# A decoder trunk's MLP: two turns of the second matrix interleaved, relu written in the order of its destination, and a second input pair transposed at once

## The chip, the core and the metric

The kernel runs on one core of a Trainium2 chip. A core has five engines that run their own instruction streams and meet at semaphores: TensorE (PE) multiplies matrices into PSUM, VectorE (DVE), ScalarE (ACT) and GpSimd (POOL) work on elements, and SyncE (SP) mostly starts DMA transfers. The metric is the device time of one execution in microseconds; lower is better.

## The reference

Two decoder layers on 256 positions of 2048 channels, in float32. Each layer has a token mixer (a gated linear recurrence in the first, causal attention in the second) and then an MLP; a layer normalisation of `alpha * x + sublayer(x)` follows each. The change is in the MLP and in the first microseconds:

```python
def _sqrelu_mlp(x, w1, w2):          # w1: 2048 x 8192, w2: 8192 x 2048
    h = jax.nn.relu(x @ w1)
    return (h * h) @ w2

x = _layer_norm(alpha * x + y, ln_g[layer, 0], ln_b[layer, 0])                    # y: the mixer's result
x = _layer_norm(alpha * x + _sqrelu_mlp(x, mlp_w1[layer], mlp_w2[layer]), ...)
```

## The kernel before

**Split numbers.** A product of float32 matrices is made of three products of rounded parts: each weight block is split into a high part `wh` (ACT, line 738) and a low part `wl` = weight minus `wh` (DVE, line 992), and each activation chunk into the two parts `src[:, c, 0, :]` and `src[:, c, 1, :]`. High times both parts and low times high are added in PSUM.

**Turns and blocks.** A weight matrix of 2048 rows is worked through in *turns* of 512 columns, and a turn in 8 *blocks* (`BLOCKS`) of 2 row chunks (`KCH`) of 128 rows. One block is one DMA of 512 KB from SP into one of 4 slots of `wst`, one split on ACT, one on DVE into one of 8 slots of `wh` and `wl`, and 12 matmuls in the MLP (`token_step`, line 422: 2 chunks, 3 products, 2 halves of 128 positions). Blocks are numbered through the whole kernel; `mm_done`, `wl_done` and the others count them. ACT and DVE run up to 7 blocks ahead of TensorE, limited by `mm_done`, and SP 4 ahead of DVE. PSUM has two halves of 4 banks; turns alternate between them, and TensorE waits on `psum_free` before it takes a half again.

**The MLP.** The 8192 hidden columns are done in 4 slabs (`SLABS`) of 2048. A slab is four w1 turns (`xin` times w1, giving the hidden values of 512 columns) and four w2 turns (`hid` times w2, added into `res`). A w1 turn leaves positions on the partitions, and the w2 turn needs hidden columns there. So after each w1 turn: ACT takes the relu out of PSUM into `sqr` (line 927), DVE multiplies it with the PSUM values (line 1322), SP writes it to DRAM in four DMAs (line 313) and reads it back in one in another order (line 318), DVE transposes blocks of 32 x 32 (line 1298), ACT makes the high part of `hid` (line 915) and DVE the low part (line 1304), which raises `pair_ready`. The engines take all this in program order: `squares_hi` on ACT and `with_squares` on DVE stand among the splits of the next turn, behind the one of block 9 on ACT and ahead of that on DVE.

Because the read brings back four neighbouring columns together, `hid` holds the hidden columns in a permuted order, and the w2 rows are loaded in the same order (`"s (p c) n -> p (s c) n"`).

Four columns' worth of chunks of `hid` come from each w1 turn, so blocks 0 to 5 of a w2 turn read what the first three w1 turns left, and blocks 6 and 7 what the fourth left. TensorE waits for it block by block:

```python
for kb in range(BLOCKS):
    pe.wait_ge(pair_ready, ready + (kb + 1))
    pe.wait_ge(wl_done, b + kb + 1)
```

**The start.** The input comes in 8 pairs of chunks. TensorE transposes a pair (`input_pair`, line 470), ACT and DVE split it into `xin`, and the blocks of the first weight matrix (`rg_w_in`) follow. The first block is split in two halves, and pair 1 is transposed between them (`opening`). Pair k+1 is transposed ahead of block k. `keep_warm` multiplies a matrix of constants (line 485); one call of it in the program is two matmul records in the trace.

Of the kernel before, what the change touches and what calls it, by code (L numbers as in the profile page):

```python
# [29 lines left out]
P = 128  # L30
# [4 lines left out]
GROUP = 4  # L35
# [45 lines left out]
Z_DVE = NG + 2  # L81

# [4 lines left out]
def build_trunk(nc, x, ln_g, ln_b, mlp_w1, mlp_w2, rg_w_in, rg_conv_w, rg_conv_b, rg_gate_a_w,  # L87
                rg_gate_a_b, rg_gate_x_w, rg_gate_x_b, rg_lambda, rg_w_out, moba_w_qkv, moba_w_out,
                rope, out):
    with ExitStack() as ctx:  # L90
# [40 lines left out]
        sqr = f2[:, 0:1024].rearrange("p (a n) -> p a n", a=HALVES)  # L131
        quad = f2[:, 1024:2048].rearrange("p (b n) -> p b n", n=P)
# [88 lines left out]
        by_quad = nc.dram_tensor("sq_by_quad", (P, HALVES * COLS), F32, kind="Internal").ap()  # L221

        def banks(half):
            return ps[:, 4 * half:4 * half + 4, :]
# [13 lines left out]
        def _(sp):  # L238
# [66 lines left out]
            def load_mlp(layer, b0, sq0, free):  # L305
                w2 = mlp_w2[layer].rearrange("(s r) n -> s r n", r=D)
                to_quad = by_quad.rearrange("(q t) (a i n) -> i t a q n", q=GROUP, a=HALVES, n=P)

                def squares_out(s, t):

                    sp.wait_ge(psum_free, free + s * (2 * NG) + t + 1)
                    for i in range(GROUP):
                        sp.dma_start(to_quad[i], sqr[i * 32:(i + 1) * 32, :, :].rearrange("t a (q n) -> t a q n", n=P))\  # L313
                          .then_inc(sq_out, 16)

                def squares_back(s, t):
                    sp.wait_ge(sq_out, (sq0 + s * NG + t + 1) * (16 * GROUP))
                    sp.dma_start(quad, by_quad.rearrange("p (b n) -> p b n", n=P)).then_inc(sq_back, 16)

                def load_w2(s, t, b, also={}):  # L320
                    slab = sp.snap(s + 0)
                    col = sp.snap(t * COLS)
                    for kb in range(BLOCKS):
                        if kb in also:
                            also[kb]()
                        src = w2[bass.ds(slab, 1), kb // 2 * COLS:(kb // 2 + 1) * COLS, bass.ds(col, COLS)]
                        src = src.rearrange("s (p c) n -> p (s c) n", c=GROUP)
                        load_block(src[:, kb % 2 * KCH:(kb % 2 + 1) * KCH, :], kb, b + kb)

                with sp.Fori(0, SLABS) as s:  # L330
# [8 lines left out]
                    for t in range(2):  # L339
                        load_w2(s, sp.snap(s * 0 + t), bw + t * BLOCKS, squares(t + 2))  # L340
# [45 lines left out]
        def _(pe):  # L386
# [3 lines left out]
            def turn(src, half, b, ready, between={}, opening=None):  # L390
# [4 lines left out]
                for kb in range(BLOCKS):  # L395
# [3 lines left out]
                    if opening and kb == 0:  # L399
# [242 lines left out]
            def mlp(b0, ready_x, ready_h, free, n):  # L642
# [4 lines left out]

                def w2(s):
                    with pe.Fori(0, NG // 2) as h:
                        token_pair(hid, b0 + NG * BLOCKS + s * SLAB_BLOCKS + h * (2 * BLOCKS),  # L650
                                   ready_h + s * (2 * NG), free + NG + s * (2 * NG) + h * 2)
# [13 lines left out]
                token_pair(hid, out, ready_h + s * (2 * NG), free_out)  # L665
# [65 lines left out]
        def _(act):  # L731
# [180 lines left out]
            def mlp(b0, sq, n):  # L912
# [4 lines left out]
                def w1_turns(s):  # L917
                    for t in range(NG):
# [8 lines left out]
                        act.activation(sqr, banks(t % 2)[:, 0:HALVES, :], ACT.Relu).then_inc(sq_relu, 1)  # L927
# [59 lines left out]
        def _(dve):  # L987
# [306 lines left out]
            def mlp(b0, sq, free, n):  # L1294
                def turn_squares(s, t):

                    dve.wait_ge(sq_back, (sq + s * NG + t + 1) * 16)
                    dve.transpose(sq_t.rearrange("p c (b t) -> p b c t", t=32),  # L1298
                                  quad.rearrange("p b (r c) -> p b c r", c=GROUP)).then_inc(sq_turned, 1)
# [13 lines left out]
                def w1_turns(s):  # L1313
                    for t in range(NG):
# [5 lines left out]
                        dve.wait_ge(sq_relu, sq + s * NG + t + 1)  # L1320

                        dve.tensor_tensor(sqr, sqr, banks(t % 2)[:, 0:HALVES, :], ALU.mult).then_inc(psum_free, 1)  # L1322
                        splits(b, LATE, NEXT)

                def w2_turn(s, t, b):
                    if t == 0:
                        with_squares(s, NG - 1, b)
                    else:
                        splits(b, START, LATE)

                w1_turns(0)
                for t in range(NG):
# [4 lines left out]
                    add_turn(t % 2, b, cols_for(t))  # L1337
                    splits(b, LATE, NEXT)
                with dve.Fori(1, SLABS - 1) as s:
                    w1_turns(s)  # L1340
                    for t in range(NG):
                        b = b0 + NG * BLOCKS + s * SLAB_BLOCKS + t * BLOCKS
                        w2_turn(s, t, b)
                        add_turn(t % 2, b, cols_for(t))
                        splits(b, LATE, NEXT)
                s = SLABS - 1
                w1_turns(s)
                for t in range(NG):
# [6 lines left out]
                    add_turn(t % 2, b, cols_for(t))  # L1355
                    splits(b, LATE, NEXT if t < NG - 2 else NEXT - 1)
# [100 lines left out]
```

## Time and profile before

| | us |
|---|---|
| median of 3 runs | 2109.48 |
| lowest and highest | 2108.84, 2110.66 |
| the profiled execution | 2110.28 |
| its span in the profile | 2108.5 |

The profile is of one execution. Times are in microseconds from the span's start. "PE" rows are matmuls and "PEld" their weight loads, which overlap. Matmuls are pipelined: the next can start before the last has ended, and their ends are modelled. In brackets at the end of a row of the timeline stands how long the engine had been idle, and what ended it.

### The profile page before, as it was taken

How to read it: one execution, taken by the hardware profiler on the slowest of the kernel's cores; microseconds unless marked ns; L12 is line 12 of the kernel's file. 1: busy time of each engine (PE TensorE's matmuls, PEld its weight loads, DVE VectorE, ACT ScalarE, POOL GpSimd, SP SyncE). 2: the span in 40 equal slices, each digit the busy share in tenths (PEclk: the TensorE clock that was granted, in tenths of full speed). 3: DMA queues.
4: the chain of work that ended last, by engine and by line, in shares of the span. 5: the costliest groups of instructions: out<-in, count | busy, mean ns of one | idle time of the engine just before them, and what ended most of it. 6: DMA issues, size and time to landing. Idle time of an engine off the chain costs nothing.

```text
span 2108.5 us, 28846 instructions
## 1 busy us (share of the span) xinstructions
PE 2091.5 (99%) x9914; PEld 1751.4 (83%) x9914; DVE 1316.9 (62%) x1246; ACT 975.1 (46%) x1140; POOL 21.3 (1%) x16
## 2 busy tenths in 40 slices
PE   9999999999999999999999999999999999999999
PEld 7898888888888888888988888888888888878887
DVE  5869666765655565565766666576755645555565
ACT  5596454443443443443644445354434434443442
POOL 0000010000000000000000000010000000000000
PEclk9999999999999999999999999999999999999999
DMA  7665757766766776675554556658766866766773
GB/s 243 190 204 187 238 180 250 248 201 197 242 219 184 242 229 195 204 253 166 190 187 161 164 169 228 201 191 255 233 199 203 256 198 190 250 198 225 241 229 100
DMA packets 249924, 439.68 MB, mean 209 GB/s; under 512 B 15056, under 2 KB 54224, under 8 KB 248816
## 3 DMA queue, kind: packets, MB, share of 16 engines
q1 hardware_dynamic: 248416, 432.79, 64.7%
q10 hardware_dynamic: 1424, 5.77, 0.7%
q8 instruction: 53, 0.87, 0.2%
q14 instruction: 31, 0.25, 0.0%
HBM read 419.63 MB, written 18.87 MB: 208 GB/s over the span
## 4 chain that ended last, share of the span: by engine, by line
PE 88%; DMA 4%; DVE 3%; issue 2%; ACT 2%; SPq 1%; ACTq 0%; DVEq 0%
PE ps L422 68%; PE ps L414 8%; PE ps L411 4%; DMA f<-sq_by_quad 2%; PE ps L707 1%; PE ps L706 1%; PE ps L705 1%; DMA sq_by_quad<-f 1%; DVE wl L992 1%; DVE gate L1066 1%; DMA wst<-in_rg_w_in_dram 1%; SPq L313 1%; ACT wh L738 1%; PE ps L552 1%; DVE f L1322 0%
## 5 line engine op out<-in xcount | busy, mean ns | idle before, releaser
L992 DVE TENSOR_TENSOR wl<-wst,wh 128x1024 fp32r<-128x1024 f32 x743 | 890.7, 1220 | 336.7 <-ACT wh L738 332.1
L738 ACT ACTIVATE wh<-wst 128x1024 fp32r<-128x1024 f32 x743 | 772.0, 1058 | 656.5 <-PE ps L422 416.1
L422 PE MATMUL ps<-wh,hid 128*128 128x512 f32 x2560 | 697.9, 390 | 5.9 <-DVE hid L1304 5.9
L422 PEld LDWEIGHTS ps<-wh,hid 128*128 128x128 f32 x2560 | 479.7, 188 | 107.9 <-issue 6.6
L422 PE MATMUL ps<-wh,xin 128*128 128x512 f32 x2048 | 548.9, 389 | 0.0
L422 PEld LDWEIGHTS ps<-wh,xin 128*128 128x128 f32 x2048 | 384.0, 188 | 79.3
L422 PE MATMUL ps<-wl,hid 128*128 128x512 f32 x1280 | 405.2, 390 | 0.0
L414 PE MATMUL ps<-xin,wh 128*128 128x512 f32 x960 | 332.4, 397 | 1.9 <-DVE wl L992 1.1
L422 PE MATMUL ps<-wl,xin 128*128 128x512 f32 x1024 | 315.2, 389 | 0.0
L422 PEld LDWEIGHTS ps<-wl,hid 128*128 128x128 f32 x1280 | 240.6, 188 | 50.2
L411 PE MATMUL ps<-xin,wl 128*128 128x256 f32 x960 | 257.3, 278 | 0.0
L422 PEld LDWEIGHTS ps<-wl,xin 128*128 128x128 f32 x1024 | 192.2, 188 | 40.0
L414 PEld LDWEIGHTS ps<-xin,wh 128*128 128x128 f32 x960 | 176.5, 189 | 39.1 <-issue 1.5
L411 PEld LDWEIGHTS ps<-xin,wl 128*128 128x128 f32 x960 | 181.0, 189 | 5.5
L1298 DVE STREAM_TRANSPOSE f<-f 128x1024 f32<-128x1024 f32 x32 | 63.9, 1997 | 189.3 <-DMA f<-sq_by_quad 189.3
L915 ACT ACTIVATE hid<-f 128x1024 fp32r<-128x1024 f32 x32 | 34.0, 1063 | 243.8 <-DVE f L1298 243.8
L1182 DVE TENSOR_TENSOR f<-f,ps 128x1024 f32<-128x1024 f32 x36 | 44.0, 1221 | 95.2 <-PE ps L422 95.2
L1322 DVE TENSOR_TENSOR f<-f,ps 128x1024 f32<-128x1024 f32 x32 | 39.1, 1221 | 43.3 <-ACT f L927 43.0
L927 ACT ACTIVATE f<-ps 128x1024 f32<-128x1024 f32 x32 | 32.8, 1026 | 48.9 <-PE ps L422 48.9
L705 PE MATMUL ps<-wh,xin 128*128 128x512 f32 x128 | 50.6, 395 | 0.0
L707 PE MATMUL ps<-wl,xin 128*128 128x512 f32 x128 | 49.8, 389 | 0.0
L706 PE MATMUL ps<-wh,xin 128*128 128x512 f32 x128 | 49.8, 389 | 0.0
(138 smaller groups left out, 835.9 us busy)
## 6 DMA issues: line engine op xcount, KB each, us to landing
wst<-in_mlp_w_dram SPq DMA_DIRECT2D x512, 512.0 KB, 4.1
wst<-in_moba_w_qkv_dram SPq DMA_DIRECT2D x96, 512.0 KB, 4.6
wst<-in_rg_w_in_dram SPq DMA_DIRECT2D x62, 512.0 KB, 4.3
wst<-in_rg_w_out_dram SPq DMA_DIRECT2D x32, 512.0 KB, 4.7
sq_by_quad<-f SPq DMA_DIRECT2D x128, 128.0 KB, 2.9
f<-sq_by_quad SPq DMA_DIRECT2D x32, 512.0 KB, 5.1
wst<-in_moba_w_out_dram SPq DMA_DIRECT2D x32, 512.0 KB, 4.5
f<-in_x_dram SPq DMA_DIRECT2D x8, 256.0 KB, 6.3
```

The source lines that it names most:

```text
L411: mm = pe.matmul(dst[:, n, 0:T], wl[:, s, w], src[:, c, 0, :], start=False, stop=(c == NC - 1))
L414: pe.matmul(dst[:, n, :], wh[:, s, w], src[:, c, :, :], start=(c == 0), stop=False)
L422: return pe.matmul(banks(half)[:, a, :], src[:, c, part, a * P:(a + 1) * P], (wl if low else wh)[:, s, w], start=(c == 0 and part + low == 0),
L705: pe.matmul(X[:, a, :], xin[:, c, 0, tok], wh[:, s, w], start=(c == 0), stop=False)
L706: pe.matmul(X[:, a, :], xin[:, c, 1, tok], wh[:, s, w], start=False, stop=False)
L707: mm = pe.matmul(X[:, a, :], xin[:, c, 0, tok], wl[:, s, w], start=False, stop=(c == NC - 1))
L738: act.activation(wh[:, off % SPLITS, :], wst[:, slot, :], ACT.Copy).then_inc(wh_done, 1)
L915: act.activation(hid[:, t * GROUP:(t + 1) * GROUP, 0, :], sq_t, ACT.Copy).then_inc(sq_hi, 1)
L992: dve.tensor_tensor(wl[:, off % SPLITS, :], wst[:, off % STAGE, :], wh[:, off % SPLITS, :], ALU.subtract).then_inc(wl_done, 1)
L1182: dve.tensor_tensor(res[:, :, cols], res[:, :, cols], banks(half)[:, 0:HALVES, :], ALU.add)\
L1298: dve.transpose(sq_t.rearrange("p c (b t) -> p b c t", t=32), quad.rearrange("p b (r c) -> p b c r", c=GROUP)).then_inc(sq_turned, 1)
L1322: dve.tensor_tensor(sqr, sqr, banks(t % 2)[:, 0:HALVES, :], ALU.mult).then_inc(psum_free, 1)
```

## The change

- In each slab, the first two w2 turns are no longer done one after the other. Their 16 blocks run in the order `W2_ORDER`: blocks 0 to 5 of turn 0, blocks 0 to 5 of turn 1, blocks 6 and 7 of turn 0, blocks 6 and 7 of turn 1. SP loads in that order, TensorE multiplies in that order (`w2_pair`, written out instead of a loop), and DVE adds turn 0 into `res` after the 14th block and turn 1 after the 16th. Turns 2 and 3 stay.
- ACT writes the relu in the order in which it leaves for DRAM, in two activations of 512 columns; DVE squares `sqr` by itself, without PSUM; the DMA writes runs of 256 elements instead of 128, and the DVE transpose reads in a row. `hid` then has its columns in natural order, and w2 is loaded in natural row order.
- At the start, pair 1 is transposed before block 0, not within it, and the first `keep_warm` has 5 matmuls, not 3.

```diff
+HELD = BLOCKS - KCH
+W2_ORDER = [(t, kb) for lo, hi in ((0, HELD), (HELD, BLOCKS)) for t in range(2) for kb in range(lo, hi)]
+W2_DONE = [W2_ORDER.index((t, BLOCKS - 1)) + 1 for t in range(2)]
...
-        sqr = f2[:, 0:1024].rearrange("p (a n) -> p a n", a=HALVES)
-        quad = f2[:, 1024:2048].rearrange("p (b n) -> p b n", n=P)
+        sqr = f2[:, 0:1024].rearrange("p (q n) -> p q n", q=GROUP)
+        quad = f2[:, 1024:2048].rearrange("p (i n) -> p i n", i=GROUP)
...
+        to_quad = by_quad.rearrange("(q t) (i n) -> i t q n", q=GROUP, i=GROUP)
...
-                to_quad = by_quad.rearrange("(q t) (a i n) -> i t a q n", q=GROUP, a=HALVES, n=P)
...
-                        sp.dma_start(to_quad[i], sqr[i * 32:(i + 1) * 32, :, :].rearrange("t a (q n) -> t a q n", n=P))\
-                          .then_inc(sq_out, 16)
+                        sp.dma_start(to_quad[i], sqr[i * 32:(i + 1) * 32, :, :]).then_inc(sq_out, 16)
...
-                def load_w2(s, t, b, also={}):
+                def load_w2(s, t, b):
...
-                        src = w2[bass.ds(slab, 1), kb // 2 * COLS:(kb // 2 + 1) * COLS, bass.ds(col, COLS)]
-                        src = src.rearrange("s (p c) n -> p (s c) n", c=GROUP)
-                        load_block(src[:, kb % 2 * KCH:(kb % 2 + 1) * KCH, :], kb, b + kb)
+                        src = w2[bass.ds(slab, 1), kb * KCH * P:(kb + 1) * KCH * P, bass.ds(col, COLS)]
+                        load_block(src.rearrange("s (k p) n -> p (s k) n", p=P), kb, b + kb)
+
+                def load_w2_pair(s, b, also):
+                    slab = sp.snap(s + 0)
+                    for n, (t, kb) in enumerate(W2_ORDER):
+                        if n in also:
+                            also[n]()
+                        src = w2[bass.ds(slab, 1), kb * KCH * P:(kb + 1) * KCH * P, t * COLS:(t + 1) * COLS]
+                        load_block(src.rearrange("s (k p) n -> p (s k) n", p=P), n, b + n)
...
-                    for t in range(2):
-                        load_w2(s, sp.snap(s * 0 + t), bw + t * BLOCKS, squares(t + 2))
+                    load_w2_pair(s, bw, {**squares(2), **{BLOCKS + n: f for n, f in squares(3).items()}})
...
-                        if opening and c == 1:
-                            opening()
+                        if halved and c == 1:
                             pe.wait_ge(wl_done, 1)
...
-            def token_step(src, half, a, c, part, low):
-                s = c // KCH % SPLITS
+            def token_step(src, half, a, c, part, low, at=None):
+                s = (c // KCH if at is None else at) % SPLITS
...
-            keep_warm(3)
+            keep_warm(5)
             input_pair(0)
             keep_warm(3)
+            input_pair(1)
...
-            turn(xin, 0, B_U, R_X, {**between, BLOCKS - 1: parameters}, opening=lambda: input_pair(1))
+            turn(xin, 0, B_U, R_X, {**between, BLOCKS - 1: parameters}, halved=True)
...
+                def w2_pair(s):
+                    b = b0 + NG * BLOCKS + s * SLAB_BLOCKS
+                    for n, (t, kb) in enumerate(W2_ORDER):
+                        if kb == 0:
+                            pe.wait_ge(psum_free, free + NG + s * (2 * NG) + t - 1)
+                        pe.wait_ge(pair_ready, ready_h + s * (2 * NG) + (kb + 1))
+                        pe.wait_ge(wl_done, b + n + 1)
+                        for c in range(kb * KCH, (kb + 1) * KCH):
+                            for part, low in ((0, 0), (1, 0), (0, 1)):
+                                for a in range(HALVES):
+                                    mm = token_step(hid, t, a, c, part, low, n)
+                        mm.then_inc(mm_done, 1)
...
-                        act.activation(sqr, banks(t % 2)[:, 0:HALVES, :], ACT.Relu).then_inc(sq_relu, 1)
+                        for a in range(HALVES):
+                            by_part = sqr.rearrange("p q (c a r) -> p a c q r", c=GROUP, a=HALVES)[:, a]
+                            by_col = banks(t % 2)[:, a, :].rearrange("p (c q r) -> p c q r", c=GROUP, q=GROUP)
+                            act.activation(by_part, by_col, ACT.Relu).then_inc(sq_relu, 1)
...
-                    dve.transpose(sq_t.rearrange("p c (b t) -> p b c t", t=32),
-                                  quad.rearrange("p b (r c) -> p b c r", c=GROUP)).then_inc(sq_turned, 1)
+                    dve.transpose(sq_t.rearrange("p c (a i t) -> p i (c a) t", a=HALVES, t=32),
+                                  quad.rearrange("p i (b r) -> p i b r", r=32)).then_inc(sq_turned, 1)
...
-                        dve.tensor_tensor(sqr, sqr, banks(t % 2)[:, 0:HALVES, :], ALU.mult).then_inc(psum_free, 1)
+                        dve.tensor_tensor(sqr, sqr, sqr, ALU.mult).then_inc(psum_free, 1)
...
                 def w2_turn(s, t, b):
+                    held = (W2_DONE[0] - BLOCKS, W2_DONE[1] - 2 * BLOCKS)
                     if t == 0:
                         with_squares(s, NG - 1, b)
+                        splits(b, LATE, LATE + held[0])
+                    elif t == 1:
+                        splits(b, LATE + held[0] - BLOCKS, LATE)
                     else:
                         splits(b, START, LATE)
+
+                def add_w2(s, t, b):
+                    add_turn(t % 2, b + (W2_DONE[t] - (t + 1) * BLOCKS if t < 2 else 0), cols_for(t))
+                    if t:
+                        splits(b, LATE, NEXT)
```

## Rows read from the trace of the kernel before

**Rows 1.** The page's busy table, TensorE: busy us, share of span, instructions.

```profile
PE 2091.5 (99%) x9914; PEld 1751.4 (83%) x9914; DVE 1316.9 (62%) x1246; ACT 975.1 (46%) x1140; POOL 21.3 (1%) x16
```

**Rows 2.** Waits over the whole span: who waited for whom, total us, times, longest.

```profile
ACT wh L738 <- PE ps L422: 416.1, 262, 1.9
...
PE ps L422 <- DVE hid L1304: 5.9, 7, 2.1
...
PE ps L517 <- ACT f L803: 0.7, 1, 0.7
```

**Rows 3.** The chain that ended last: start us, us, what.

```profile
745.37 1.04 ACT f L927
...
760.60 1.24 DVE hid L1304
761.95 158.08 PE ps L422 x696
...
1832.02 1.04 ACT f L927
...
1850.38 159.66 PE ps L422 x696
```

**Rows 4.** Timeline of TensorE around the first wait for line 1304: start us, us.

```profile
409.92 1.07 PE L422 MATMUL ps<-wh,hid 128*128 128x512 f32 x4
410.83 0.61 PE L422 MATMUL ps<-wl,hid 128*128 128x512 f32 x2
412.68 1.19 PE L422 MATMUL ps<-wh,hid 128*128 128x512 f32 x4 [1.24 <-DVE hid L1304]
413.71 0.62 PE L422 MATMUL ps<-wl,hid 128*128 128x512 f32 x2
```

**Rows 5.** Windows: busy us of each engine, then granted clock (PEclk), DMA share, GB/s.

```profile
1851.50:1855.00 3.50, 3.50 (x10) 2.74 (x9) 3.32 (x3) 1.32 (x2) 0.00 (x0) 0.51 0.73 238
```

**Rows 6.** Timeline of the first microseconds, SP's issues, TensorE and DVE.

```profile
0.74 1.50 SPq L261 DMA_DIRECT2D f<-in_x_dram  x3
...
4.74 1.12 PE L470 MATMUL ps<-ident,f 128*128 128x128 f32 x4 [1.06 <-DMA f<-in_x_dram]
...
5.65 1.49 PE L485 MATMUL ps<-ones 128*128 128x128 f32 x6
...
7.96 1.19 PE L414 MATMUL ps<-xin,wh 128*128 128x512 f32 x2 [0.82 <-DVE wl L1014]
...
10.66 1.05 PE L470 MATMUL ps<-ident,f 128*128 128x128 f32 x4
11.37 0.89 PE L414 MATMUL ps<-xin,wh 128*128 128x512 f32 x2
...
13.03 0.60 PE L470 MATMUL ps<-ident,f 128*128 128x128 f32 x4
13.33 1.23 DVE L992 TENSOR_TENSOR wl<-wst,wh 128x1024 fp32r<-128x1024 f32 x1 [0.26 <-ACT wh L738]
...
14.70 0.47 PE L414 MATMUL ps<-xin,wh 128*128 128x512 f32 x1 [1.07 <-DVE wl L992]
```

**Rows 7.** DMA issues of the stretch 1.60 to 1.75: count, KB each, us to landing.

```profile
wst<-in_rg_w_in_dram ACTq DMA_DIRECT2D x1, 512.0 KB, 7.4
...
f<-in_x_dram SPq DMA_DIRECT2D x1, 256.0 KB, 5.9
```

**Rows 8.** Groups of instructions by form: count, busy us, mean ns, idle before.

```profile
L1182 DVE TENSOR_TENSOR f<-f,ps 128x1024 f32<-128x1024 f32 x36 | 44.0, 1221 | 95.2 <-PE ps L422 95.2
...
L927 ACT ACTIVATE f<-ps 128x1024 f32<-128x1024 f32 x32 | 32.8, 1026 | 48.9 <-PE ps L422 48.9
...
L758 ACT ACTIVATE xin<-ps 128x512 fp32r<-128x512 f32 x8 | 4.8, 598 | 16.6 <-PE ps L470 16.6
```

**Rows 9.** DMA issues of the whole span: count, KB each, median us to landing.

```profile
wst<-in_mlp_w_dram SPq DMA_DIRECT2D x512, 512.0 KB, 4.1
...
wst<-in_rg_w_out_dram SPq DMA_DIRECT2D x32, 512.0 KB, 4.7
```

More of the change, by code:

```diff
@@ L312, in squares_out @@
                     for i in range(GROUP):
-                        sp.dma_start(to_quad[i], sqr[i * 32:(i + 1) * 32, :, :].rearrange("t a (q n) -> t a q n", n=P))\
-                          .then_inc(sq_out, 16)
+                        sp.dma_start(to_quad[i], sqr[i * 32:(i + 1) * 32, :, :]).then_inc(sq_out, 16)
                 def squares_back(s, t):
                     sp.wait_ge(sq_out, (sq0 + s * NG + t + 1) * (16 * GROUP))
-                    sp.dma_start(quad, by_quad.rearrange("p (b n) -> p b n", n=P)).then_inc(sq_back, 16)
-                def load_w2(s, t, b, also={}):
+                    sp.dma_start(quad, by_quad.rearrange("p (i n) -> p i n", i=GROUP)).then_inc(sq_back, 16)
+                def load_w2(s, t, b):
                     slab = sp.snap(s + 0)
@@ L388, in _, with turn @@
             by_twos = [(n, low) for m in range(0, GROUP, 2) for low in range(2) for n in (m, m + 1)]
-            def turn(src, half, b, ready, between={}, opening=None):
+            def turn(src, half, b, ready, between={}, halved=False):
                 dst = banks(half)
@@ L398, in turn @@
                     pe.wait_ge(pair_ready, ready + (kb + 1))
-                    if opening and kb == 0:
+                    if halved and kb == 0:
                         pe.wait_ge(first_lo, 1)
@@ L646, in mlp @@
                 token_pair(xin, b0 + 2 * BLOCKS, ready_x, free + 2)
+                def w2_pair(s):
[10 more added lines that the diff above has]
+                        mm.then_inc(mm_done, 1)
                 def w2(s):
-                    with pe.Fori(0, NG // 2) as h:
-                        token_pair(hid, b0 + NG * BLOCKS + s * SLAB_BLOCKS + h * (2 * BLOCKS),
-                                   ready_h + s * (2 * NG), free + NG + s * (2 * NG) + h * 2)
+                    w2_pair(s)
+                    token_pair(hid, b0 + NG * BLOCKS + s * SLAB_BLOCKS + 2 * BLOCKS,
+                               ready_h + s * (2 * NG), free + NG + s * (2 * NG) + 2)
                 def w1(s):
@@ L664, in mlp @@
                 free_out = free + NG + s * 2 * NG
-                token_pair(hid, out, ready_h + s * (2 * NG), free_out)
+                w2_pair(s)
                 last_pair(out + 2 * BLOCKS, ready_h + s * (2 * NG), free_out + 2, n)
@@ L1319, in w1_turns @@
                             splits(b, START, LATE)
-                        dve.wait_ge(sq_relu, sq + s * NG + t + 1)
-                        dve.tensor_tensor(sqr, sqr, banks(t % 2)[:, 0:HALVES, :], ALU.mult).then_inc(psum_free, 1)
+                        dve.wait_ge(sq_relu, (sq + s * NG + t + 1) * HALVES)
+                        dve.tensor_tensor(sqr, sqr, sqr, ALU.mult).then_inc(psum_free, 1)
                         splits(b, LATE, NEXT)
                 def w2_turn(s, t, b):
+                    held = (W2_DONE[0] - BLOCKS, W2_DONE[1] - 2 * BLOCKS)
                     if t == 0:
                         with_squares(s, NG - 1, b)
+                        splits(b, LATE, LATE + held[0])
+                    elif t == 1:
+                        splits(b, LATE + held[0] - BLOCKS, LATE)
                     else:
                         splits(b, START, LATE)
+                def add_w2(s, t, b):
+                    add_turn(t % 2, b + (W2_DONE[t] - (t + 1) * BLOCKS if t < 2 else 0), cols_for(t))
+                    if t:
+                        splits(b, LATE, NEXT)
                 w1_turns(0)
@@ L1336, in mlp @@
                     dve.wait_ge(prepped, NG * n + t + 1)
-                    add_turn(t % 2, b, cols_for(t))
-                    splits(b, LATE, NEXT)
+                    add_w2(0, t, b)
                 with dve.Fori(1, SLABS - 1) as s:
@@ L1343, in mlp @@
                         w2_turn(s, t, b)
-                        add_turn(t % 2, b, cols_for(t))
-                        splits(b, LATE, NEXT)
+                        add_w2(s, t, b)
                 s = SLABS - 1
@@ L1354, in mlp @@
                     w2_turn(s, t, b)
-                    add_turn(t % 2, b, cols_for(t))
-                    splits(b, LATE, NEXT if t < NG - 2 else NEXT - 1)
+                    if t < NG - 2:
+                        add_w2(s, t, b)
+                    else:
+                        add_turn(t % 2, b, cols_for(t))
+                        splits(b, LATE, NEXT - 1)
                     statistics(t, turns + 1)
```

2 lines of the change are left out of this document (removed).

## The prediction, on record before the changed kernel ran

> **What bounds the kernel now.** I read the busy table first. TensorE (PE) is busy 99% of the span [rows 1], and its matmuls are pipelined, so that view only says where to look: what is left to win lies in the places where TensorE stands still, and these are few. The table of waits names them. TensorE waited for line 1304, the DVE subtraction that finishes the low half of `hid`, 7 times, 5.9 us in all, the longest 2.1 us; beyond the first microseconds hardly anything else held it [rows 2]. Everything else waits for TensorE: ACT's weight split alone stood 416.1 us behind the matmuls [rows 2]. So a microsecond taken from a TensorE wait is a microsecond of the kernel, unless something behind it is late as well.
>
> The chain of waits tells where these seven waits are: each is one slab's step from the first MLP matrix (w1) to the second (w2). The last w1 turn ends, ACT takes the relu at 745.37, DVE squares it, four DMAs write it to DRAM, one brings it back, DVE turns it and subtracts the rounded half at 760.60, and TensorE goes on at 761.95 [rows 3]. That is 16.5 us from the relu's start to the end of line 1304 (760.60 and 1.24). In the meantime TensorE has blocks 0 to 5 of w2's first turn. One block is 12 matmuls; four start within 0.91 us [rows 4], so a block takes 2.72 us and six take 16.3. The chain is longer than its cover by little when the DMAs land early (745.37) and by 2.1 us when they land late: the chain that begins at 1832.02 lets TensorE go on at 1850.38 [rows 3], so it ends about 18.2 us after its start.
>
> **What a wait costs.** The idle time in the table begins at the modelled end of a matmul, not when the next could have started. At 410.83 two matmuls show 0.61 us, where two starts at the normal pace take 0.45 [rows 4]: 0.16 is to be added to each. The next group starts at 412.68 instead of 411.28, and its four matmuls then take 1.03 to the next start instead of 0.91 [rows 4], 0.12 more. Seven waits are 5.9 + 7 x 0.16 + 7 x 0.12 = 7.9 us. The eighth slab shows no wait.
>
> The wait of 2.1 us had a sequel: from 1851.5 to 1855 the granted clock was 0.51 [rows 5], the lower of the array's two levels (1.2 instead of 2.4 GHz), and the stretch of 696 matmuls behind it took 159.66 us where the same stretch took 158.08 elsewhere [rows 3]: 1.6 us more. Together the steps to w2 cost this execution 9.5 us.
>
> **The change, part by part.** *Interleaving.* Twelve blocks (six of turn 0, six of turn 1) now run before the first that needs the last squares. TensorE comes to it 12 x 2.72 = 32.6 us after the turn's start, against a chain of 16.5 to 18.2 us: at least 14 us to spare. All seven waits go, and with them the drop of the clock: -9.5 us. No matmul is added, and their shapes stay.
>
> What is late next? ACT stands at the squares with the splits of block 10 and later queued behind it, DVE with those of block 9 and later. The low half of block 9 is done before line 1304 starts at 760.60, 15.2 us after the relu began [rows 3], and TensorE needs it after 9 x 2.72 = 24.5 us. Blocks 10 to 13 follow at DVE's pace. Cover 9 us; beyond it each late microsecond would be TensorE's. The add of turn 0 comes two blocks (5.4 us) before its PSUM half is wanted by turn 2, and takes 1.22 us [rows 8]; the splits behind it serve blocks five and more ahead. In a layer's first slab DVE has two more operations of such a size between the two adds (`prepare`); they sit behind the add of turn 0 and delay only that of turn 1, whose half is wanted a whole turn later. Cost 0.
>
> *Relu in destination order.* One activation of 1024 columns (1026 ns) becomes two of 512; the nearest row is a 512-column read of PSUM, 598 ns [rows 8]. That is 0.17 us per turn more on ACT, 32 times, in a chain with 14 us to spare, while ACT has its 416 us of waiting for TensorE. How a write in runs of 32 elements is priced no row shows. Between 0 and a doubling (1.2 us more) it stays below the spare time, so 0 on TensorE's path. The multiply keeps its size, the transpose reads in a row instead of every fourth element, the write has runs of 1 KB instead of 512 B. All may shorten the chain, and nothing waits for it any more: 0, from both sides.
>
> *Natural row order of w2.* The load has as many runs of 2 KB as before, from other rows. The nearest row is `rg_w_out`, of the same width and order: 4.7 us to landing against 4.1 for the MLP loads [rows 9]. Four slots go round in issue, landing, ACT's split and DVE's. TensorE takes four blocks in 10.9 us; take off about 2.7 for the rest of the round, and a landing of up to 8.2 us is hidden. Cost 0, unless landings double.
>
> *Second input pair at once.* Now the four transposes of pair 1 stand in the middle of block 0 (10.66), and block 1's weights are not ready until 14.56, since ACT copies that pair before it splits them; TensorE waits until 14.70 [rows 6]. After the change the transposes start when that input lands. It is the second of three loads issued from 0.74 to 2.24 [rows 6], so at about 1.25, and takes 5.9 us [rows 7]: 7.16; before that point TensorE runs the six warm-up matmuls from 5.65. Block 0 began at 7.96 [rows 6]. Four transposes at 1.05 us, of which the last overlaps, push it to about 8.1: 0.15 lost. Its first half took 2.70 (7.96 to 10.66) and ends at 10.8. The second half took 1.66 (11.37, behind the transposes, to 13.03); starting earlier, more of it runs at the lower clock, so I take 1.9, end 12.7. Transposes of pair 2, 0.4 to the next start: block 1 at 13.1. Its weights: landed at 9.1 (issued between 1.60 and 1.75, 7.4 us [rows 7]), split by ACT in about 1.05 and by DVE in 1.23 [rows 6], ready at 11.4. So block 1 starts at 13.1 instead of 14.70: -1.6 us. Does it last? Each later block follows its predecessor, and the only wait until TensorE is the bound again is 0.7 us for ACT at line 803 [rows 2], whose chain goes back through block 0 to 7, so it moves along. The four added warm-up instructions (1.49 us for six, so 0.25 each [rows 6]) fit the 1.06 us that TensorE idles before 4.74: 0.
>
> **Sum.** The profiled execution took 2110.28 us (span 2108.5 and 1.8 around it), 0.8 above the median of the runs. I reckon from it, since its waits are those that I counted: 2110.3 - 9.5 - 1.6 = **2099.2 us**.
>
> **The rivals.** *The clock rises earlier.* Four transposes take 1.05 us at 10.66 and 0.60 at 13.03 [rows 6], so the array reached its upper level between them, after work with gaps. With the gaps before 4.74 and 7.96 closed it might do so before block 0. Then block 0's halves take some 1.5 and 1.4 us, and with the transposes block 1 starts at 11.5, just as its weights are ready: 3.2 instead of 1.6 us, **2097.6**. Against it: one of the two gaps is only narrowed. The Trainium skill (TensorE: Matmul & The Clock Gate, Part 1: The HAM clock gate) has activity release a clock that is throttled by default; the transposes agree.
>
> *The start gives nothing* (the input lands later, or the chain of the first turns takes it back): **2100.8**. For it: that chain runs through ACT, DVE and DMAs until line 803.
>
> *The wait moves to the weights.* ACT and DVE still stand at the squares in the order of their programs; if the splits of blocks 9 to 13 came more than 9 us later than now, TensorE would wait as long as before: about **2108 to 2110**. Against it: the slab with no wait for `hid` shows none for weights either.
>
> *Slower: more drops of the clock.* TensorE now changes between PSUM halves inside a pair of turns. If this made it falter at each of the 8 places enough to lower the clock, at 1.6 us a drop [rows 3, 5], that is 12.8 us against 11.1 gained, **2112 or more**; from seven drops on it decides. For it: one drop did follow a wait. Against it: the matmuls already alternate banks within a half at an even 0.91 us for four [rows 4]. The Trainium skill (TensorE: Matmul & The Clock Gate, A second HAM failure mode: psum-queue depth-cycling) describes such faltering in a kernel that cycles through banks; by it the sum would be 2112 or above, by the row 2099.2.
>
> **Chances.** Forecast 0.53, earlier clock 0.23, no gain at the start 0.11, moved wait 0.06, clock drops or something like them 0.07. About 0.2% (4.2 us) is what a measurement of this kernel can tell. The first three cases lie beyond it: faster 0.87, same 0.06, slower 0.07. The range takes in those three, 0.87 of the chance, with a microsecond below for the size of the early clock and two above for waits that remain in part: 2096.6 to 2102.8.
>
> **What would show it.** Right: TensorE's table has no wait for line 1304; granted clock 1.00 through all w2 turns; the stretch from one w1 start to the next without an odd gap; block 1 of the first turn at about 13.1 (or 11.5), with the transposes of pair 1 ahead of block 0. The squares' chain may be as long as ever. Wrong: a wait for a weight split (line 992) at blocks 9 to 13, `wst` landings near 8 us, a clock below 1.00 inside a pair, or block 1 still near 14.7.

## The result, and the profile after

| | before, us | after, us |
|---|---|---|
| median of 5 runs each | 2109.48 | 2096.86 |
| lowest and highest | 2105.6, 2116.34 | 2096.76, 2096.97 |
| the profiled execution | 2110.28 | 2096.86 |
| its span | 2108.5 | 2095.0 |

The ratio is 0.9934, with a 95% interval from 0.992 to 0.9949: faster by 10.8 to 16.9 us. The forecast was 2099.2; the time lies at the lower end of its range, which began at 2096.6. The changed kernel also repeats itself within 0.2 us, where the kernel before spreads over some 10.

The busy table answers to [rows 1]: TensorE has 5.6 us less of busy time in a span that is 13.5 us shorter.

```profile
PE 2085.9 (100%) x9918; PEld 1749.5 (84%) x9918; DVE 1290.4 (62%) x1246; ACT 975.1 (47%) x1172; POOL 21.3 (1%) x16
```

The table of TensorE's waits answers to [rows 2]: who waited for whom, total us, times, longest.

```profile
PE ps L490 <- POOL ident L374: 2.0, 1, 2.0
PE ps L739 <- ACT f L997: 1.1, 4, 0.3
PE ps L419 <- DVE wl L1014: 0.8, 1, 0.8
PE ps L475 <- DMA f<-in_x_dram: 0.8, 1, 0.8
PE ps L628 <- ACT f L888: 0.2, 1, 0.2
```

This is the whole table. The subtraction that ends the squares' chain (line 1326 now) is not in it, no weight split of a w2 block has come in its place, and the wait at old line 803 is gone too. The chain that ended last agrees with it (start us, us, what). [Rows 3] had ACT, DMAs and DVE between the w1 and the w2 matmuls of a slab; now nearly the whole MLP of a layer is one unbroken piece of TensorE.

```profile
309.79 685.46 PE ps L427 x3024
...
1394.21 690.92 PE ps L427 x3048
```

Two windows around the w2 pairs of two slabs (busy us of each engine, then granted clock) answer to [rows 5]: 1.00, where the stretch after the longest wait had 0.51. The pairs of the other six slabs read 1.00 as well.

```profile
400.00:450.00 50.00, 50.00 (x223) 41.38 (x222) 32.25 (x28) 20.89 (x20) 0.00 (x0) 1.00 0.68 218
1820.00:1870.00 50.00, 50.00 (x222) 41.42 (x221) 28.55 (x26) 21.76 (x22) 0.00 (x0) 1.00 0.72 229
```

The groups by form, and the DMA issues (KB each, median us to landing), answer to [rows 8, 9]. The transpose that reads in a row takes 1245 ns instead of 1997. The relu is two pieces of 595 ns, so the write in runs of 32 elements cost ACT nothing beside the 598 ns of the forecast. The last row holds the loads of both MLP matrices. Taken apart by the order of their issue, those of w1 land in 4.0 us (median) as before, and those of w2 in 5.5 us in the first two turns of a slab and 5.0 in the others, where before they took 4.9 and 3.8. The longest of w2 takes 7.8, below the 8.2 that the prediction held to be hidden.

```profile
L1320 DVE STREAM_TRANSPOSE f<-f 128x1024 f32<-128x1024 f32 x32 | 39.9, 1245 | 180.9 <-DMA f<-sq_by_quad 180.9
L949 ACT ACTIVATE f<-ps 128x512 f32<-128x512 f32 x64 | 34.7, 595 | 81.0 <-PE ps L427 81.0
...
wst<-in_mlp_w_dram SPq DMA_DIRECT2D x512, 512.0 KB, 4.7
```

The first microseconds answer to [rows 6]: timeline of TensorE, ACT and DVE.

```profile
4.50 1.11 PE L475 MATMUL ps<-ident,f 128*128 128x128 f32 x4
5.41 0.94 PE L490 MATMUL ps<-ones 128*128 128x128 f32 x6
...
7.09 0.66 PE L475 MATMUL ps<-ident,f 128*128 128x128 f32 x4 [0.75 <-DMA f<-in_x_dram]
7.71 0.70 PE L419 MATMUL ps<-xin,wh 128*128 128x512 f32 x2
...
9.49 1.06 ACT L757 ACTIVATE wh<-wst 128x1024 fp32r<-128x1024 f32 x1 [1.10 <-DMA wst<-in_rg_w_in_dram]
...
10.58 1.23 DVE L1014 TENSOR_TENSOR wl<-wst,wh 128x1024 fp32r<-128x1024 f32 x1 [1.47 <-ACT wh L757]
...
11.96 0.47 PE L419 MATMUL ps<-xin,wh 128*128 128x512 f32 x1 [0.78 <-DVE wl L1014]
```

Pair 1's transposes begin at 7.09 (7.16 forecast). But they take 0.66 us where pair 0's take 1.11, and the six warm-up matmuls before them 0.94 where before they took 1.49 [rows 6]: the array is on its upper level (2.4 GHz) before block 0, not in its middle. The trace's own record of the granted clock agrees: its first entry, at the upper level, stands at 5.61 us here and at 11.78 in the kernel before. Block 1 starts at 11.96 instead of 14.70, and now it waits only for its own weights, landed at 9.47 and split until 11.8.

Set side by side, the spans differ by 13.5 us: 2.74 up to block 1, 0.96 more until the first `token_step` of the first layer's output matrix (213.58, before 217.28), which is the wait of 0.7 at old line 803 with the 0.28 that the prediction adds for each wait's restart, and 9.8 for everything later. The forecast had 1.6, 0 and 9.5.

### The profile page after: what moved, and what is told of

Its sections match the earlier page's. It is cut to its first block, busy times and chain, and to the rows that moved or that the text cites. A ratio compares the mean times of both kernels' runs of the same rounds, so it can differ in the third digit from the quotient of the medians.

```text
span 2095.0 us, 28820 instructions
## 1 busy us (share of the span) xinstructions
PE 2085.9 (100%) x9918; PEld 1749.5 (84%) x9918; DVE 1290.4 (62%) x1246; ACT 975.1 (47%) x1172; POOL 21.3 (1%) x16
## 4 chain that ended last, share of the span: by engine, by line
PE 99%; DMA 0%; ACT 0%; issue 0%; DVE 0%; ACTq 0%
PE ps L427 75%; PE ps L419 11%; PE ps L416 5%; PE ps L726 1%; PE ps L725 1%; PE ps L724 1%; PE ps L558 1%; PE ps L739 0%; DMA wst<-in_rg_w_in_dram 0%; PE ps L524 0%; PE ps L523 0%; PE ps L525 0%; PE ps L596 0%; PE ps L714 0%; PE ps L599 0%; PE ps L575 0%
## 5 line engine op out<-in xcount | busy, mean ns | idle before, releaser
L1320 DVE STREAM_TRANSPOSE f<-f 128x1024 f32<-128x1024 f32 x32 | 39.9, 1245 | 180.9 <-DMA f<-sq_by_quad 180.9
L1204 DVE TENSOR_TENSOR f<-f,ps 128x1024 f32<-128x1024 f32 x36 | 43.9, 1220 | 94.5 <-PE ps L427 94.5
L1344 DVE TENSOR_TENSOR f<-f 128x1024 f32<-128x1024 f32 x32 | 39.2, 1225 | 76.6 <-ACT f L949 76.6
L949 ACT ACTIVATE f<-ps 128x512 f32<-128x512 f32 x64 | 34.7, 595 | 81.0 <-PE ps L427 81.0
```

The lines of the kernel that those rows point to most:

```text
L949: act.activation(by_part, by_col, ACT.Relu).then_inc(sq_relu, 1)
L1204: dve.tensor_tensor(res[:, :, cols], res[:, :, cols], banks(half)[:, 0:HALVES, :], ALU.add)\
L1320: dve.transpose(sq_t.rearrange("p c (a i t) -> p i (c a) t", a=HALVES, t=32), quad.rearrange("p i (b r) -> p i b r", r=32)).then_inc(sq_tu ...
L1344: dve.tensor_tensor(sqr, sqr, sqr, ALU.mult).then_inc(psum_free, 1)
```

## The experiments

Theory: the squares' seven waits vanish because twelve blocks lie between, and the start is worth a term of its own, larger than forecast since the clock rises early. The main rival: the shorter squares' chain (the new layout) takes the waits away, and the interleaving is not needed. The kernel before varies from run to run, so each kernel is compared with the runs of before beside it (17 with median 2110.92 for e1, e2, e3 and e10; 7 with 2113.72 for e4, e5, e6 and e8; 9 with 2111.52 for e7, e9 and e11), and the changed versions also with the 2096.86 of the changed kernel. The changed kernel was timed only for the result above, not in these sets, so small differences from it are read from the traces (waits, and the start of block 1) rather than from the times.

### The start alone (e1_start_only)

The kernel before with the start of the changed one.

```diff
...
-            keep_warm(3)
+            keep_warm(5)
             input_pair(0)
             keep_warm(3)
+            input_pair(1)
...
```

> The kernel before with the edit of the start alone. Theory 1: the start is worth 3.7 us, 2.7 because the array reaches its upper clock before block 0 and 0.9 because the wait for ACT at line 803 goes with it. Block 1 then starts near 12.0, the wait at line 803 is gone, the waits for the squares stay (5 to 6 us of idle), time about 2106. Rival: the wait at line 803 was chance and has nothing to do with the start; then it shows here too, and the edit is worth 1.6 (clock as before, block 1 near 13.1) to 2.7: about 2107 to 2108. Either way the runs should be as far apart as those of the kernel before, since the squares' chain is the old one.

Measured: median 2111.29 of 12 runs (2107.15 to 2113.84), ratio 0.9996 (0.9982 to 1.001). The median is above both forecasts, and the interval holds a gain of 2.7 us as well as none, so the time can't tell: the squares' waits vary by more than the start can give. The table of TensorE's waits and the timeline of this kernel can.

```profile
PE ps L421 <- DVE hid L1304: 7.6, 5, 2.1
...
PE ps L517 <- ACT f L803: 0.4, 1, 0.4
```

```profile
7.16 0.66 PE L469 MATMUL ps<-ident,f 128*128 128x128 f32 x4 [0.57 <-DMA f<-in_x_dram]
...
11.55 0.47 PE L413 MATMUL ps<-xin,wh 128*128 128x512 f32 x1
```

The squares' waits are there in full. Block 1 starts at 11.55, the transposes of pair 1 take 0.66: the early clock needs nothing of the MLP edits. The wait at line 803 is still there.

### The MLP edits alone (e2_mlp_only)

The changed kernel with the start of before (the diff above, backwards).

> The changed kernel with the old start: pair 1 within block 0 and three warm-up matmuls. No wait for the squares, runs within some 0.5 us of each other. Theory 1 (start worth 3.7): 2100.6, block 1 near 14.7 and a wait of about 0.9 at the line of the gates (803 before). Rival (that wait was chance): 2099.6, block 1 near 14.7 and no such wait.

Measured: 2099.53 (2099.43 to 2100.07), ratio 0.9945 (0.993 to 0.9959). The spread is gone with the waits, so small terms can be read: the start is worth 2099.53 - 2096.86 = 2.67 us, and in the two traces block 1 starts 2.70 apart (14.66 and 11.96). TensorE's timeline is that of [rows 6] again:

```profile
10.62 1.05 PE L476 MATMUL ps<-ident,f 128*128 128x128 f32 x4
...
13.03 0.60 PE L476 MATMUL ps<-ident,f 128*128 128x128 f32 x4
14.66 0.47 PE L420 MATMUL ps<-xin,wh 128*128 128x512 f32 x1 [1.03 <-DVE wl L1014]
```

No wait at old line 803 here, though the start is the old one. So that wait does not belong to the start; it came in five of the eleven experiments, between 0.3 and 0.9 us, with either start. The MLP edits are worth 2110.92 - 2099.53 = 11.4 us by medians.

### The new layout, turn after turn (e3_in_turn, e10_layout_only)

The changed kernel with the w2 turns one after the other; e10 has the old start as well.

```diff
-W2_ORDER = [(t, kb) for lo, hi in ((0, HELD), (HELD, BLOCKS)) for t in range(2) for kb in range(lo, hi)]
+W2_ORDER = [(t, kb) for t in range(2) for kb in range(BLOCKS)]
```

> The changed kernel with W2_ORDER in turn again: eight blocks of turn 0, then eight of turn 1; the relu's order, the natural rows and the new start stay. Theory 1: the interleaving is what takes the waits away, but the new layout shortens the chain too (transpose 2.00 to 1.25, write 2.9 to 2.5, relu 0.2 longer: about 1 us), so waits over 1 us keep their excess: 1 to 4 us of idle, time 2098 to 2101, runs apart by some us. Rival A: the layout alone is enough, no waits, 2096.9. Rival B: the layout does nothing for the chain, all waits stay, about 2106.7.

> The kernel before with the new layout alone (relu in destination order, natural rows), blocks in turn, old start. Theory 1: that of the run in turn with the new start, plus 3.7: 2102 to 2105. Rival A (the layout alone is enough): 2100.6. Rival B (the layout does nothing): 2109 to 2110.

Measured: e3 2099.86 (2099.24 to 2101.97), e10 2101.23 (2100.2 to 2102.75; ratio 0.9954, 0.9939 to 0.9969). The waits for the squares, first of e3, then of e10:

```profile
PE ps L427 <- DVE hid L1326: 1.7, 2, 1.5
```

```profile
PE ps L428 <- DVE hid L1326: 0.4, 1, 0.4
```

From the start of the relu to the end of the last subtraction the chain takes 14.5 to 17.8 us in e3, median 15.7, over a cover of about 16: mostly it just fits. So the rival holds as far as this: the layout alone gives 2110.92 - 2101.23 = 9.7 of the 11.4 us. Some of it is not the layout's: in e10's trace block 1 starts at 14.25, 0.4 us earlier than in e2, and one turn more runs at the faster of the two paces of the last section (0.37 us). What it leaves is the tail of late DMAs, up to 1.5 us a wait, and the run-to-run spread.

### The old layout, interleaved (e4_old_layout)

The changed kernel with relu, multiply, DMA runs, transpose and w2 rows as before.

```diff
...
-                        for a in range(HALVES):
...
-                            act.activation(by_part, by_col, ACT.Relu).then_inc(sq_relu, 1)
+                        act.activation(sqr, banks(t % 2)[:, 0:HALVES, :], ACT.Relu).then_inc(sq_relu, 1)
...
-                        dve.tensor_tensor(sqr, sqr, sqr, ALU.mult).then_inc(psum_free, 1)
+                        dve.tensor_tensor(sqr, sqr, banks(t % 2)[:, 0:HALVES, :], ALU.mult).then_inc(psum_free, 1)
...
```

> The changed kernel with the old layout: relu in one activation, runs of 512 bytes to DRAM, permuted hidden columns and w2 rows; the interleaving and the new start stay. Theory 1: interleaving and layout are two ways to the same waits, and with 32.6 us of cover a chain of 16.5 to 18.2 us hurts nobody: 2096.9, no wait for the squares, runs within 0.5 us. Rival: the layout gives something of its own (loads of w2, DVE's shorter transpose): 1 to 3 us slower than the changed kernel.

Measured: 2097.33 (2097.09 to 2097.66), ratio 0.9922 (0.9906 to 0.9939). No wait for the squares, though the chain has 16.6 to 18.8 us. Either edit suffices for most of the 11.4 us; the interleaving takes all of it and the spread too, and on top of it the layout is worth nothing that a wait shows.

### What makes the early clock (e5_warm3, e6_warm5_pair_within)

e5 leaves the first `keep_warm` at 3 and keeps pair 1 ahead of block 0; e6 has 5 and transposes pair 1 within block 0.

```diff
-            keep_warm(5)
+            keep_warm(3)
```

> The changed kernel with 3 matmuls in the first warm-up instead of 5; pair 1 still ahead of block 0. Theory 1: the gap before the first transposes is what kept the array at its lower clock into block 0 in the kernel before; with it back the clock rises where it did before (transposes at 1.05 until about 11.8), block 1 starts near 13.1, time 2098.0 to 2098.5, which is what the prediction had for the start. Rival: moving pair 1 is enough for the clock: block 1 near 12.0, 2096.9.

> The changed kernel with pair 1 back within block 0; the 5 warm-up matmuls stay. Theory 1: the clock rises early, but block 1's weights wait for ACT's copy of pair 1: first half 7.8 to 9.3, transposes 0.6, copy, split and low split 2.9: block 1 near 12.9, time 2097.8. Rival: without pair 1 in the gap before block 0 the clock stays low as before: block 1 near 14.7, 2099.5.

Measured: e5 2097.91 (2096.49 to 2098.94), e6 2098.35 (2097.87 to 2099.58). The runs of e5 reach below those of the changed kernel, so the timelines decide. That of e5:

```profile
5.50 1.49 PE L490 MATMUL ps<-ones 128*128 128x128 f32 x6
7.08 1.12 PE L475 MATMUL ps<-ident,f 128*128 128x128 f32 x4
7.85 1.20 PE L419 MATMUL ps<-xin,wh 128*128 128x512 f32 x2
...
12.48 0.48 PE L419 MATMUL ps<-xin,wh 128*128 128x512 f32 x1
```

And that of e6:

```profile
5.55 1.44 PE L491 MATMUL ps<-ones 128*128 128x128 f32 x6
7.86 0.70 PE L420 MATMUL ps<-xin,wh 128*128 128x512 f32 x2 [0.87 <-DVE wl L1036]
...
12.91 0.47 PE L420 MATMUL ps<-xin,wh 128*128 128x512 f32 x1 [1.14 <-DVE wl L1014]
```

With 3 warm-ups, block 0 still begins at the lower level (its first pair of matmuls takes 1.20 us); with 5 it begins at the upper level whether pair 1 stands before it or within it. The record of the granted clock begins, at the upper level, at 11.78 us in the kernel before, 10.89 in e5, 6.81 in e6 and 5.61 in the changed kernel. So it is the work in the first gap that brings the clock forward by some 5 us; the moved transposes bring 0.9. The traces of the other kernels bear it out: the record begins between 10.8 and 11.8 in all four with three warm-up matmuls, and between 5.3 and 8.1 in all nine with five. The two halves of the edit: moving pair 1 alone brings block 1 to 12.48 (13.1 expected), warming alone to 12.91, both to 11.96.

### How far the cover reaches (e7_two_between, e8_back_twice, e9_back_twice_in_turn)

e7 puts only two blocks of turn 1 between, e8 reads the squares back twice, one after the other (the same data, so only time is added), e9 does that turn after turn.

```diff
-W2_ORDER = [(t, kb) for lo, hi in ((0, HELD), (HELD, BLOCKS)) for t in range(2) for kb in range(lo, hi)]
+W2_ORDER = [(t, kb) for t, lo, hi in ((0, 0, HELD), (1, 0, 2), (0, HELD, BLOCKS), (1, 2, BLOCKS)) for kb in range(lo, hi)]
```

```diff
-                    sp.dma_start(quad, by_quad.rearrange("p (i n) -> p i n", i=GROUP)).then_inc(sq_back, 16)
+                    for again in range(2):
+                        if again:
+                            sp.wait_ge(sq_back, (sq0 + s * NG + t) * 32 + 16)
+                        sp.dma_start(quad, by_quad.rearrange("p (i n) -> p i n", i=GROUP)).then_inc(sq_back, 16)
...
```

> The changed kernel with only two blocks of turn 1 between block 5 and block 6 of turn 0 (then the other six of turn 1). Cover of the last squares: eight blocks, 21.8 us, against a chain of 14.4 to 17. Theory 1 (what counts is that the chain ends inside its cover): 2096.9, no wait for the squares, runs within 0.5 us. Rival (the depth of six matters, because ACT and DVE come back late to the splits): waits for the squares or for weights, 1 to 5 us slower.

> The changed kernel with the squares read back from DRAM twice, the second read after the first: some 5.5 us more in each chain (about 20.5 instead of 15). Theory 1: still 12 us of cover left, no wait for the squares and none for weights: 2096.9. Rival (the wait moves to the weights): ACT and DVE stand at the squares 5.5 us longer, and splits from block 9 on come late: waits for line 1014 behind the sixteen blocks, 1 to 20 us slower.

> The second read of the squares, as in the run with the interleaving, but with the blocks of w2 in turn. Theory 1: the chain of some 20 us (19.9 in the median there) has a cover of 16 us and each of the 8 steps waits about 3.9 us: 31 us, and a drop of the clock after some of them, 1.6 each: 2096.9 + 31 to 44, so 2128 to 2141, against 2102.7 with the interleaving. Rival (the added read costs something else, and the order of the blocks has little to do with it): 2103 to 2108.

Measured: e7 2098.4 (2098.06 to 2099.03) with no wait for squares or for w2 weights; e8 2102.68 (2102.21 to 2103.29); e9 2175.76 (2173.58 to 2176.86), ratio 1.03 (1.0279 to 1.0321). The last section says where the 1.5 us of e7 go. Two blocks between (a cover of 21.8 us) are enough for a chain of up to 17.5.

In e8 no wait stands at the squares, but others have come:

```profile
PE ps L430 <- DVE f L1207: 2.4, 2, 2.1
...
PE ps L430 <- DVE wl L1017: 1.4, 1, 1.4
```

The chain of 19.9 us (median) is far from the cover of 32.6. The second wait is block 9's split in the first slab of the second layer. The first row is turn 2 waiting for its PSUM half, because DVE's add of turn 0 (line 1207) comes late as well; the longest of these, 2.1 us, stands 21 us behind block 9's in the same slab. The prediction had 0 for that add. Timelines of TensorE, ACT and DVE around it:

```profile
1476.99 1.07 PE L430 MATMUL ps<-wh,hid 128*128 128x512 f32 x4
```

```profile
1484.00 1.07 ACT L952 ACTIVATE f<-ps 128x512 f32<-128x512 f32 x2
```

```profile
1500.52 1.25 DVE L1323 STREAM_TRANSPOSE f<-f 128x1024 f32<-128x1024 f32 x1 [5.47 <-DMA f<-sq_by_quad]
1501.69 1.18 DVE L1017 TENSOR_TENSOR wl<-wst,wh 128x1024 fp32r<-128x1024 f32 x1
1502.95 1.22 DVE L1329 TENSOR_TENSOR hid<-f,hid 128x1024 fp32r<-128x1024 f32 x1
```

The w2 turn begins at 1476.99, but ACT takes the relu only at 1484.00, 7 us late: it and DVE are still behind from the squares of the turns before. The transposes of this slab lie 23.8 us apart, and a w1 turn is 8 x 2.72 = 21.8, so each turn's squares start later than those before. In the first slabs of the two layers the last relu is 4.6 and 7.0 us late, in the other slabs 1.3 to 3.0; why the first is worse no run shows. DVE then stands at the read-back, and block 9's split (1501.69), right behind, comes too late.

e9 shows the same without the interleaving. The wait table, then the timeline of ACT, then that of TensorE, then a window behind the wait:

```profile
PE ps L430 <- DVE hid L1329: 58.3, 8, 10.3
```

```profile
397.62 1.07 ACT L952 ACTIVATE f<-ps 128x512 f32<-128x512 f32 x2
```

```profile
392.42 1.07 PE L430 MATMUL ps<-wh,hid 128*128 128x512 f32 x4
...
417.39 2.08 PE L430 MATMUL ps<-wh,hid 128*128 128x512 f32 x4 [8.49 <-DVE hid L1329]
```

```profile
417.40:422.00 4.60, 4.60 (x13) 3.65 (x14) 3.52 (x3) 3.05 (x3) 0.00 (x0) 0.60 0.80 249
```

The relu is 5.2 us late (392.42 to 397.62), the chain about 19.7 long, the cover 16.3: 8.6, and the row has 8.49. Over e3 the waits make 58.3 - 1.7 = 56.6 of the 75.9 us; the other 19.3, some 2.4 for each of eight, are the stretches behind them at the lower level (0.60, four matmuls in 2.08 us instead of 1.07). Counted in the trace, the 60 matmuls behind each wait take 1.6 to 3.0 us longer than at the pace of the upper level, 19.3 in all. The Trainium skill (TensorE: Matmul & The Clock Gate, HAM oscillation — how this bites in real kernels) describes a wait behind which the next stretch starts cold; these rows agree.

The theory's sum for e9 was reckoned from the chain alone, and came to about half of what was measured: the lateness of one turn adds to the next. With the interleaving the same long chain costs 5.8 us (e8 over the changed kernel) instead of 76, so the interleaving is a protection, and not only a way round waits that the shorter layout would have removed.

### Block 1's weights earlier (e11_block1_on_sp)

Since block 1 now waits for weights that land at 9.47, its load was moved from ACT's queue to SP's, behind the second input pair.

```diff
-                if kb > 1:
+                if kb > 0:
...
-            act.dma_start(wst[:, 1, :].rearrange("p (k n) -> p k n", k=KCH), first[1]).then_inc(stage_full[1], 16)
```

> The changed kernel with the load of block 1's weights moved from ACT's queue, third there, to SP's, directly behind input pair 1. In the changed kernel these weights land at 9.5, 0.5 after input pair 2, and TensorE waits 0.8 us for their split at 11.96. If they land by 8.4, ACT splits them right behind its copy of pair 1 and block 1 starts when its predecessor is done, near 11.1: 2096.0. Rival: pair 2 and block 2 land later by as much, and block 2 waits instead: 2096.9.

Measured: 2097.07 (2096.93 to 2097.41) against 2096.86: not faster. The wait is gone:

```profile
11.32 0.48 PE L419 MATMUL ps<-xin,wh 128*128 128x512 f32 x1
```

Block 1 starts 0.64 us earlier, and at the first attention iteration the lead is 0.98. Three iterations later it is lost. The chain rows that start the four iterations, of e11 and then of the changed kernel:

```profile
1074.39 0.67 PE ps L739 x2
1148.03 0.67 PE ps L739 x2
1221.67 0.67 PE ps L739 x2
1295.31 0.67 PE ps L739 x2
```

```profile
1075.37 0.67 PE ps L739 x2
1148.63 0.67 PE ps L739 x2
1221.88 0.67 PE ps L739 x2
1295.13 0.67 PE ps L739 x2
```

One iteration takes 73.64 us in the one and 73.25 in the other, with the same instructions and the same waits; the last section says what differs.

## Why the prediction was right or wrong

**Right: the place and the cure.** The seven waits stood where the chain of waits put them, and all are gone; the clock stays at 1.00 through the pairs of turns, and no split of blocks 9 to 13 took their place. The term of 9.5 us measured 9.8 between the two executions, and 11.4 by medians (e2). Counted from start to start of the matmuls, the seven waits and the drop of the clock cost the profiled execution 9.5, as the prediction had it. The other runs of the kernel before have no trace; that their waits were longer than those of the profiled execution is likely from the spread, which goes with the waits, but not shown. The rival with more drops of the clock did not come: 1.00 in the pairs of all eight slabs. The faltering that the Trainium skill (TensorE: Matmul & The Clock Gate, A second HAM failure mode: psum-queue depth-cycling) describes in a kernel that cycles through banks, and which by the prediction would have given 2112, did not show here.

**Wrong: the size of the start, 1.6 us.** The step that failed is "the second half ... I take 1.9", with the first half at 2.70: the clock taken as before, and so block 1 at 13.1. The halves took 1.47 (7.71 to 9.18) and 1.40 (to 10.58), block 1 was at 11.96, and the start is worth 2.7 (2.74 in the profiles, 2.67 by e2). What happened is the rival "the clock rises earlier", to which the prediction gave 0.23; its 11.5 was 0.46 early, because the weights were not ready before 11.8. The objection that decided against it, one gap "only narrowed", was no argument: e6 has that gap (0.87 us) and the early clock, e5 closes it and has not. The first gap, filled by the four warm-up instructions that were priced at 0, was the one that counted. With 2.7 for 1.6 the prediction's own sum is 2098.1. That the time lies inside the range at all is owed to the room left in it for this rival.

**Wrong: the wait at line 803 "moves along".** It had 0.7 us before and none after, 0.96 us with its restart. e1 (early start) has it, e2 (late start) has not: it comes and goes among kernels with either start, and could have been given neither to the start nor to the sum. These two terms, 1.1 and 0.96, and 0.3 on everything later are the 2.4 us between the forecast gain of 11.1 and 13.5.

**Half right: the layout at 0.** On top of the interleaving it changes no wait (e4). That "nothing waits for it any more" hid what it is worth by itself: the transposing DVE step is 0.75 us shorter and the median of the chain at the step to w2 drops from 17.6 (e4) to 14.9 (the changed kernel). Without the interleaving, that shorter chain takes up to 9.7 of the 11.4 us (e10).

**Wrong, without cost here: the cover of 9 us.** The prediction counted it from the start of one chain. In the first slab of the second layer, where the lateness of the turns before had added up to 7.0 us, e8 used it up with a chain 5.0 us longer. By these two kernels the margin is another: the squares of one turn, with the splits queued between, must take less than a w1 turn of 21.8 us. In the changed kernel they do, since the last relu of every slab starts 0.2 us after its w2 turn; how close they come no run measures.

## What to carry to other kernels

When a wait is a tail of late transfers over a cover that nearly suffices, price every edit that shortens the chain and every edit that lengthens the cover as rivals for the same microseconds; the sum of both is hardly more than either. A cover counted from one chain is too large when chains follow one another on the same engines: compare the chain's period, with all that is queued inside it, with the period of what it hides behind. At the start of a kernel, ask of every instruction added to an idle gap what it does to the clock, and take the level from the durations of equal instructions.

## What the runs showed of the hardware

**Two paces of the same matmuls.** In `turn` 512-column and 256-column matmuls alternate. Twelve of them take 2.08 us or 2.12 us from start to start, and the pace holds for whole turns, some nine groups of twelve at a time, which makes 0.37 to 0.39 us each. Of 133 such groups the changed kernel, like the kernel before, e1, e2, e5, e8 and e9, has 18 slow ones (0.73 us over the fast pace); e10 has 9 (0.37), e4 27 (1.10), e11 36 (1.46), e3, e6 and e7 45 (1.83). No wait and no clock shows it. It accounts for the small differences that the waits leave: e7 is 1.5 us above the changed kernel, of which 1.10 are pace and 0.36 a later block 1; e4 0.5, of which 0.37 and 0.11; e11 gives 0.73 for its 0.64. What chooses the pace was not found. It differs between kernels whose edits lie far from these turns, and since each kernel has one trace, it may differ between executions too.

**The clock column at the start.** In the kernel before, the windows view gives 1.00 from 7 to 11.5 us, the stretch in which four transposes took 1.05 us instead of 0.60 [rows 6]:

```profile
7.00:11.50 4.50, 3.68 (x14) 3.18 (x13) 1.42 (x3) 0.53 (x2) 0.00 (x0) 1.00 1.07 386
```

